# Matrix-state mixer: arithmetic between the small products and the chunk loop moved into the phase of the small products

**Profiler page.** The page is one execution under the profiler, slowest core; times in us unless marked ns, Lnnn a source line. Parts: engine busy times, 40 slices in busy tenths (PEclk is TensorE's granted clock), DMA queues, the critical chain, the costliest instruction groups (busy, mean ns, idle before and its releaser), DMA issues. The chain is left out here.

```text
span 2695.1 us, 44690 instructions
## 1 busy us (share of the span) xinstructions
PE 2286.9 (85%) x17640; PEld 2069.3 (77%) x17640; DVE 1398.3 (52%) x2524; ACT 1053.5 (39%) x1908; POOL 106.8 (4%) x108
## 2 busy tenths in 40 slices
PE   6899878999695578779997944699989897879998
PEld 6787547999693478679997944499989685549998
DVE  3353636654664733476545464666454343546645
ACT  3321625543343222255434422555344222535533
POOL 0000300000000000100000031100000000300000
PEclk8999898999797787789998976799999997989999
DMA  6631673555241000145543500345535442665552
GB/s 243 208 101 62 219 278 126 165 165 164 71 143 55 5 2 2 67 131 165 166 158 113 164 32 32 116 163 165 164 118 198 155 126 100 222 214 172 165 164 81
DMA packets 109408, 361.09 MB, mean 134 GB/s; under 512 B 12821, under 2 KB 13717, under 8 KB 105749
## 3 DMA queue, kind: packets, MB, share of 16 engines
q1 hardware_dynamic: 106900, 354.08, 39.8%
q10 hardware_dynamic: 2304, 4.20, 0.4%
HBM read 346.27 MB, written 28.61 MB: 139 GB/s over the span
## 5 line engine op out<-in xcount | busy, mean ns | idle before, releaser
L306 PE MATMUL bank<-uh,parts 128*128 128x288 f32 x1856 | 554.7, 299 | 30.2 <-DVE ul L360 30.2
L598 DVE TENSOR_TENSOR parts<-ring,parts 128x1024 fp32r<-128x1024 f32 x328 | 400.9, 1224 | 338.8 <-ACT parts L528 338.8
L307 PE MATMUL bank<-ul,parts 128*128 128x288 f32 x1856 | 550.7, 297 | 0.0
L308 PE MATMUL bank<-uh,parts 128*128 128x288 f32 x1856 | 548.8, 296 | 0.0
L528 ACT ACTIVATE parts<-ring 128x1024 fp32r<-128x1024 f32 x328 | 345.8, 1058 | 494.3 <-issue 241.7
L306 PE MATMUL bank<-hidden_high,parts 128*128 128x288 f32 x1280 | 383.1, 299 | 34.8 <-DVE hidden_low L652 34.8
L307 PE MATMUL bank<-hidden_low,parts 128*128 128x288 f32 x1280 | 381.0, 298 | 0.0
L308 PE MATMUL bank<-hidden_high,parts 128*128 128x288 f32 x1280 | 379.6, 297 | 0.0
L306 PEld LDWEIGHTS bank<-uh,parts 128*128 128x128 f32 x1856 | 351.1, 189 | 32.0 <-DVE ul L360 31.5
L308 PEld LDWEIGHTS bank<-uh,parts 128*128 128x128 f32 x1856 | 352.5, 190 | 0.0
L307 PEld LDWEIGHTS bank<-ul,parts 128*128 128x128 f32 x1856 | 351.6, 189 | 0.4
(11 more groups left out here) (529 smaller groups left out, 3364.0 us busy)
## 6 DMA issues: line engine op xcount, KB each, us to landing
ring<-in_wts SPq DMA_DIRECT2D x428, 512.0 KB, 3.5
xp<-in_cmp SPq DMA_DIRECT2D x112, 256.0 KB, 3.0
raw<-in_slc SPq DMA_DIRECT2D x64, 256.0 KB, 4.0
shared<-in_slc SPq DMA_DIRECT2D x64, 256.0 KB, 3.9
out_win_out<-in_win SPq DMA_DIRECT2D x16, 1016.0 KB
raw<-in_winT SPq DMA_DIRECT2D x8, 1024.0 KB, 7.5
shared<-in_winT SPq DMA_DIRECT2D x8, 1024.0 KB, 6.8
w<-in_w SPq DMA_DIRECT2D x2, 2048.0 KB, 8.4
```

Source lines behind the costliest of these rows:

```text
L306: pe.matmul(out, wh, src_h(k), start=(start and k == 0), stop=False)
L307: pe.matmul(out, wh, src_l(k), start=False, stop=False)
L308: mm = pe.matmul(out, wl, src_h(k), start=False, stop=(stop and k == 7))
L598: dve.tensor_tensor(parts[:, n % NHIGH, 1, :], ring(ch, first + n), parts[:, n % NHIGH, 0, :].bitcast(F32), ALU.subtract).then_inc(s["spli ...
```

**Old kernel.**

| | before |
|---|---|
| time, median of 3 runs (lowest to highest) | 2699.32 us (2698.04 to 2700.26) |
| the profiled execution's own time / its span | 2696.89 us / 2695.1 us |
| PE busy | 2286.9 us (85% of the span) |
| DVE busy | 1398.3 us (52%) |
| ACT busy | 1053.5 us (39%) |
| POOL busy | 106.8 us (4%) |
| granted PE clock, mean over the span | 0.909 of full speed |

**Reference program.**

```python
def rwkv7_mix(u, shift, S0, mu, w_r, w_k, w_v, w_o, w0, w1, w2, a0, a1, a2, g1, g2, k_k, k_a, r_k, lnx_w, lnx_b):
    ...
    xx = jnp.concatenate([shift[:, None].astype(u.dtype), u[:, :-1]], axis=1) - u
    xr, xw, xk, xv, xa, xg = (u + xx * mu[j] for j in range(6))
    r = xr @ w_r
    w_log = -jax.nn.softplus(-(w0 + jnp.tanh(xw @ w1) @ w2)) - 0.5
    k = xk @ w_k
    v = xv @ w_v
    a = jax.nn.sigmoid(a0 + (xa @ a1) @ a2)
    g = jax.nn.sigmoid(xg @ g1) @ g2
    kk = hd(k * k_k)
    kk = kk / jnp.maximum(jnp.sqrt(jnp.sum(kk * kk, axis=-1, keepdims=True)), 1e-12)
    k = k * (1 + (a - 1) * k_a)
    ...
    decay = jnp.exp(-jnp.exp(hd(w_log)))
    S, y = rwkv7_scan(S0.astype(jnp.float32), rh, decay, kh, vh, -kk, kk * hd(a))
    ...
```

**Modification.** In the phase of the large and small products DVE goes on after its last mix: it forms kk, scales and scans the decays tile by tile as ACT evicts w, clamps the sums of squares, shifts the scanned sums, and forms the products of k and a with the rate and with kk. ACT squares kk in two halves before it evicts w, and takes the inverse root before it evicts g. PE sums the squares of each head between the products of a and those of g; the banks of g are released by the clamps. The factor of the keys is written to `u` in place of `x2`. The phase that follows holds only the exponentials and the products with them; a new buffer, `rise`, and the sums' own buffer `cum` take two of the three large exponentials, so that these no longer share `x2`.

```diff
@@ -1253,6 +1253,9 @@
         k, v, a, g, w = (sb(x, [P, KT, N]) for x in ("k", "v", "a", "g", "w"))
         hl = sb("hl", [P, 4, N])
         edge = sb("edge", [P, KT, 1 + DB])
+        mcol, em, ec = sb("mcol", [P, KT, NCH]), sb("em", [P, KT, NCH]), sb("ec", [P, KT, len(SEGS)])
+        omka = sb("omka", [P, KT])
+        kk_, cum = xx, x1
         u = ch.u
         bt = lambda x: x[:, :, SEQ:N].rearrange("p k (b t) -> p k b t", b=DB)
         late = first + 27 + SLOTS
@@ -1262,7 +1265,7 @@
         norm_phase(ch, ch.h, u, f"nmix{i}")
 
         with scratch(nc, "xh", [P, 2, KT, N], F32R) as xh, scratch(nc, "xl", [P, 2, KT, N], F32R) as xl, \
-                scratch(nc, "parts", [P, 2, 2, QW], F32R) as parts, Phase(nc, "dve edged mixed x_high x_low high_made split done room stored") as s:
+                scratch(nc, "parts", [P, 2, 2, QW], F32R) as parts, Phase(nc, "dve edged mixed x_high x_low high_made split done room stored kk_made squared summed ssum scanned logged rooted") as s:
             @s["block"].sync
             def _(sp):
                 sp.wait_ge(s["edged"], 2)
@@ -1319,6 +1322,30 @@
                     for t in range(KT):
                         mix(n, t)
                 dve.wait_ge(s["mixed"], 6 * KT)
+                dve.wait_ge(s["room"], 8 + 16)
+                for t in range(KT):
+                    dve.tensor_scalar(kk_[:, t, :], k[:, t, :], ch.p("kk", t, 1), None, ALU.mult).then_inc(s["kk_made"], 1)
+                step(dve.tensor_scalar(omka[:, :], ch.p("ka"), -1.0, 1.0, ALU.mult, ALU.add))
+                dve.wait_ge(s["done"], 26)
+                for t in range(KT):
+                    dve.wait_ge(s["room"], 8 + 28 + t + 1)
+                    step(dve.tensor_scalar(w[:, t, :], w[:, t, :], -float(np.exp(-0.5)), None, ALU.mult))
+                    dve.tensor_tensor_scan(cum[:, t, :], ch.c("seg"), w[:, t, :], 0.0, ALU.mult, ALU.add).then_inc(s["scanned"], 1)
+                for t in range(KT):
+                    dve.wait_ge(s["summed"], t + 1)
+                    dve.tensor_scalar(x2[:, t, :], ch.bank[(4 + 16 + t) % 8][:, 0:N], 1e-24, None, ALU.max).then_inc(s["ssum"], 1)
+                dve.wait_ge(s["scanned"], KT)
+                pc = cum[:, :, 0:SEQ].rearrange("p k (c t) -> p k c t", c=NCH)
+                step(dve.tensor_copy(mcol[:, :, :].unsqueeze(3), pc[:, :, :, CH // 2 - 1:CH // 2]))
+                step(dve.tensor_tensor(pc, pc, mcol[:, :, :].unsqueeze(3).broadcast_to((P, KT, NCH, CH)), ALU.subtract))
+                dve.wait_ge(s["ssum"], KT)
+                for t in range(KT):
+                    dve.wait_ge(s["room"], 8 + 28 + 8 + t + 1)
+                    step(dve.tensor_scalar(u[:, t, :], a[:, t, :], ch.p("ka", t, 1), omka[:, t:t + 1], ALU.mult, ALU.add))
+                step(dve.tensor_tensor(k[:, :, :], k[:, :, :], u[:, :, :], ALU.mult))
+                dve.wait_ge(s["rooted"], 1)
+                step(dve.tensor_tensor(kk_[:, :, :], kk_[:, :, :], x2[:, :, :], ALU.mult))
+                step(dve.tensor_tensor(a[:, :, :], a[:, :, :], kk_[:, :, :], ALU.mult))
 
             @s["block"].tensor
             def _(pe):
@@ -1344,9 +1371,17 @@
                     wait_loaded(ch, pe, first + 27 + q)
                 lb = lambda j: ring(ch, first + 27 + j)
                 for n in range(3):
+                    if n == 2:
+                        for t in range(KT):
+                            pe.wait_ge(s["squared"], t // 4 + 1)
+                            pe.wait_ge(s["room"], 8 + 28 + 8 + t + 1)
+                            pe.matmul(ch.bank[(4 + 16 + t) % 8][:, 0:N], ch.c("headsum"), x2[:, t, :], start=True, stop=True).then_inc(s["summed"], 1)
                     for t in range(KT):
                         tt = 28 + 8 * n + t
-                        pe.wait_ge(s["room"], max(tt + 1, 36))
+                        if n < 2:
+                            pe.wait_ge(s["room"], max(tt + 1, 36))
+                        else:
+                            pe.wait_ge(s["ssum"], t + 1)
                         out = ch.bank[tt % 8][:, 0:N]
                         if n < 2:
                             mm = pe.matmul(out, lb(n)[0:64, t * P:(t + 1) * P], hl[0:64, n, :], start=True, stop=True)
@@ -1378,7 +1413,16 @@
                 for t, (m, f) in enumerate(((64, ACT.Tanh), (64, ACT.Copy), (128, ACT.Sigmoid), (32, ACT.Sigmoid))):
                     act.wait_ge(s["done"], 24 + t + 1)
                     act.activation(hl[0:m, t, :], ch.bank[t][0:m, 0:N], f).then_inc(s["room"], 1)
+                act.wait_ge(s["done"], 28)
+                for f in range(2):
+                    act.wait_ge(s["kk_made"], 4 * f + 4)
+                    act.activation(x2[:, 4 * f:4 * f + 4, :], kk_[:, 4 * f:4 * f + 4, :], ACT.Square).then_inc(s["squared"], 1)
                 for n, dst in enumerate((w, a, g)):
+                    if n == 2:
+                        act.wait_ge(s["ssum"], KT)
+                        act.activation(x2[:, :, :], x2[:, :, :], ACT.Ln).then_inc(s["logged"], 1)
+                        act.wait_ge(s["logged"], 1)
+                        act.activation(x2[:, :, :], x2[:, :, :], ACT.Exp, scale=-0.5).then_inc(s["rooted"], 1)
                     for t in range(KT):
                         tt = 28 + 8 * n + t
                         act.wait_ge(s["done"], tt + 1)
@@ -1388,78 +1432,34 @@
                         else:
                             act.activation(dst[:, t, :], src, ACT.Copy).then_inc(s["room"], 1)
                 act.wait_ge(s["room"], 8 + 52)
+                act.wait_ge(s["rooted"], 1)
 
         ar = sb("ar", [P, KT, 2, N])
 
-        mcol, em, ec = sb("mcol", [P, KT, NCH]), sb("em", [P, KT, NCH]), sb("ec", [P, KT, len(SEGS)])
-        omka = sb("omka", [P, KT])
-        kk_, cum = xx, x1
-        with Phase(nc, "dve squared summed ssum logged rooted cums exp1 exp2 exp3 used") as s:
+        with scratch(nc, "rise", [P, KT, N]) as rise, Phase(nc, "dve exps cum_less") as s:
             @s["block"].scalar
             def _(act):
-                act.wait_ge(s["squared"], 1)
-                act.activation(x2[:, :, :], kk_[:, :, :], ACT.Square).then_inc(s["exp1"], 1)
-                act.wait_ge(s["ssum"], 1)
-                act.activation(x2[:, :, :], x2[:, :, :], ACT.Ln).then_inc(s["logged"], 1)
-                act.wait_ge(s["logged"], 1)
-                act.activation(x2[:, :, :], x2[:, :, :], ACT.Exp, scale=-0.5).then_inc(s["rooted"], 1)
-                act.wait_ge(s["cums"], 1)
-                act.activation(em[:, :, :], mcol[:, :, :], ACT.Exp).then_inc(s["exp2"], 1)
-                act.activation(x2[:, :, :], cum[:, :, :], ACT.Exp).then_inc(s["exp2"], 1)
-                act.wait_ge(s["used"], 1)
-                act.activation(x2[:, :, :], cum[:, :, :], ACT.Exp, scale=-1.0).then_inc(s["exp3"], 1)
-                act.wait_ge(s["used"], 2)
-                act.activation(x2[:, :, :], cum[:, :, :], ACT.Exp).then_inc(s["exp3"], 1)
-
-            @s["block"].tensor
-            def _(pe):
-                pe.wait_ge(s["exp1"], 1)
-                for t in range(KT):
-                    mm = pe.matmul(ch.bank[t][:, 0:N], ch.c("headsum"), x2[:, t, :], start=True, stop=True)
-                mm.then_inc(s["summed"], 1)
+                act.activation(rise[:, :, :], cum[:, :, :], ACT.Exp).then_inc(s["exps"], 1)
+                act.activation(x2[:, :, :], cum[:, :, :], ACT.Exp, scale=-1.0).then_inc(s["exps"], 1)
+                act.wait_ge(s["cum_less"], 1)
+                act.activation(cum[:, :, :], cum[:, :, :], ACT.Exp).then_inc(s["exps"], 1)
+                act.activation(em[:, :, :], mcol[:, :, :], ACT.Exp).then_inc(s["exps"], 1)
+                act.wait_ge(s["exps"], 4)
 
             @s["block"].vector
             def _(dve):
                 step = Steps(dve, s["dve"])
-                for t in range(KT):
-                    step(dve.tensor_scalar(kk_[:, t, :], k[:, t, :], ch.p("kk", t, 1), None, ALU.mult))
-                dve.sem_inc(s["squared"], 1)
-
-                step(dve.tensor_scalar(w[:, :, :], w[:, :, :], -float(np.exp(-0.5)), None, ALU.mult))
-                for t in range(KT):
-                    step(dve.tensor_tensor_scan(cum[:, t, :], ch.c("seg"), w[:, t, :], 0.0, ALU.mult, ALU.add))
-
-                step(dve.tensor_scalar(omka[:, :], ch.p("ka"), -1.0, 1.0, ALU.mult, ALU.add))
-                dve.wait_ge(s["summed"], 1)
-
-                for t in range(KT):
-                    step(dve.tensor_scalar(x2[:, t, :], ch.bank[t][:, 0:N], 1e-24, None, ALU.max))
-                dve.sem_inc(s["ssum"], 1)
-                dve.wait_ge(s["rooted"], 1)
-                step(dve.tensor_tensor(kk_[:, :, :], kk_[:, :, :], x2[:, :, :], ALU.mult))
-                for t in range(KT):
-                    step(dve.tensor_scalar(x2[:, t, :], a[:, t, :], ch.p("ka", t, 1), omka[:, t:t + 1], ALU.mult, ALU.add))
-                step(dve.tensor_tensor(k[:, :, :], k[:, :, :], x2[:, :, :], ALU.mult))
```

(25 more changed lines are left out.)

**Outcome.** Faster: a run takes 1.2% less time than it did.

| | before | after |
|---|---|---|
| time, median of 4 runs each (lowest to highest) | 2699.68 us (2698.04 to 2700.26) | 2667.3 us (2664.46 to 2669.75) |
| ratio, 95% interval | | 0.9879 [0.9867, 0.9891] |
| the profiled execution's own time / span | 2696.89 / 2695.1 us | 2666.5 / 2664.7 us |
| first transpose of the chunk loop, from the span's start | 898.85 us | 865.20 us |
| from the end of the last mix to that transpose | 88.0 us | 53.8 us |

The kernel became 32.4 us faster (29.4 to 35.9 by the interval).

The account below looks back on a forecast made before the run. The vector engine's chain was taken to bound the stretch before the chunk loop: products phase to near 849 us, handover 2.3, exponential 2.1, operations and copies 13.4, ending near 867 instead of 897.9; saving 31 us, so 2668.5 us (2663 to 2676).

Parts of the forecast that it names:

- The work moves into the vector engine's idle time behind the last mix: Phase of the products: about half of the 58.7 us stretch of work moves into 30.59 us of vector engine idle time.
- What counts is the chain: From 822.5 us on the vector engine is the chain, priced operation by operation, ending near 849 us.
- The wait for logarithm and exponential is hidden under the shift and the key factors: Vector engine in the products phase: the 5.68 us wait is hidden under the shift and key factors.
- The gate's products come later by the clamps: Products phase: the clamps release the gate's products later; they end near 843 us, evictions near 844.5, both before 849.
- The first phase ends near 849 us, and a handover of 2.3 us follows: Products phase ends some 10 us later than before, near 849; then a 2.3 us handover between phases.
- the clamps, priced at 3.9 us: Vector engine chain in the products phase: the clamps take 3.9 us.
- scaling with scan, priced at 8.4: Vector engine chain, tile by tile: scaling and scan take 8.4 us, 6.30 of it the scan.
- shift and key factors, priced at 2.5 and 3.8: Vector engine chain: shift about 2.5 us, key factors about 3.8 us, the latter priced like the clamps.
- What follows moves forward by the same amount: Chunk loop and what follows move forward by the 31 us saved, since the loop's loads are long in place.
- The strongest way to the other side: TensorE returns at its lower clock, both chunks at half speed: up to 64 us, giving 2732 us; slower had chance 0.02.
- The number: Whole kernel: 2668.5 us, range 2663 to 2676; faster by over 0.2% had chance 0.96.

**Why the prediction was right.**

The forecast was 31 us saved ahead of the chunk loop, and 2668.5 us in all; 34.2 us were saved there, and the time went from 2699.68 to 2667.3 us. The main cause of the 32.4 us: the vector engine, whose chain of operations sets the length between the last mix and the chunk loop, stood idle there for 47.0 us and now does for 14.1 us, with the same work (40.97 us busy before, 39.73 after). This stretch, from the end of the last mix (the last vector work that both kernels do at the same place) to the first transpose of the chunk loop, shrank from 88.0 to 53.8 us, by 34.2. Lengthened again by 22.7 us, with clears of a dead buffer while TensorE stands idle, it made the kernel 22.8 us slower, so what is saved in this stretch is saved at the end, within the 4.4 us by which runs of one kernel differ there.

- *The work moves into the vector engine's idle time behind the last mix.* Right, and this is the larger part. With the move alone, and the exponentials still in their shared buffer, the stretch was 58.4 us: 29.6 of the 34.2 us. With the new buffers alone it was 83.4 us: 4.6 us. The two parts add up.
- *What counts is the chain, not the sum of the work that is moved.* Two part moves showed it, both with the new buffers. With only the chain of the inverse key lengths moved the stretch was 70.2 us, as a chain of single durations had given it ahead of the run (70.2). With only scaling, scan, shift and key factors moved it was 72.4 us, again as the chain gave it: 21 us of work and waits had been taken away, and only 15.6 us were saved. The clamps, which had waited 1.40 us for the sums behind the scan, then waited 6.67 us, although the product of k with its factor (2.56 us) had taken a part of the scan's place. So the scan is worth its time only if the sums move too.
- *The wait for logarithm and exponential is hidden under the shift and the key factors.* Right: the 5.68 us of before do not occur in the changed kernel. The exponential ends at 839.38 us, and the product that reads it starts at 842.55. The gate's products come later by the clamps, as forecast, with the last eviction at 843.56 us and the phase's end at 847.70.
- *The first phase ends near 849 us, and a handover of 2.3 us follows.* Both terms were too long by a little. The phase ended at 847.2, if the 0.5 us by which the changed kernel is late at the last mix are taken off: the clamps, priced at 3.9 us, took 2.98, now without a wait of the vector engine for itself between them, and scaling with scan, priced at 8.4, took 8.0; shift and key factors, priced at 2.5 and 3.8, took 2.5 and 3.7. The handover took 1.0 us. In the kernel before, and with the key lengths alone moved, SyncE issues four loads of 1.75 us together when the last product of the gate is done, and the next phase starts only after that, 2.3 us behind the last eviction; in the changed kernel the vector engine is still busy then and the issues are hidden. In all eight traces the next phase starts 0.95 to 1.01 us behind the last of the issues or the last operation, whichever ends later. That reading rests on the traces; the issues were not moved by themselves. These two make up the 3 us by which the stretch was saved beyond the forecast 31.
- *What follows moves forward by the same amount.* Not in each trace. In the first one the part from the first transpose to a fixed operation behind the mixer took 298.4 us where before it took 292.2, so that 6.2 of the 34.2 us were given back there; another trace of the same kernel took 292.1 us, and its time was lower by 3.8 us in the median, 2663.5. For 3.6 us of the difference the rows show the granted clock of TensorE, which stood at a mean of 0.52 in the sample stage in the one trace and at 0.65 in the other; why it rose later in the one is open. That a short stretch makes this more likely is not excluded: of the three traces in which the stretch is under 60 us two took 298.4 and 300.8 us here, of the five with a longer one none took more than 293.9. The Trainium skill, "TensorE: Matmul & The Clock Gate", Part 1: The HAM clock gate, says that the number of matmuls which a kernel runs at the lower clock at its start differs from run to run. The two traces show the like in the middle of a kernel.
- *The strongest way to the other side was a chunk loop at the lower level throughout, 2732 us.* It did not come: in the 35 us that begin 26.15 us behind the first transpose, where the forecast had read a granted clock of 0.96, the changed kernel has 0.96 too, and from the first transpose to the sample stage it took 192.2 us in one trace and 191.3 in the other, against 191.4 before. What was left of it is the 6 us of one trace.
- *The number.* That 2667.3 us came within 1.2 us of the forecast is in part luck: the stretch was shortened by 3 us more than forecast, and the first trace gave 6.2 us back behind it. Measured again, the same kernel took 2663.5 us, near the lower end of the forecast range (2663 to 2676), and was 38.3 us faster than the kernel before beside it (2701.8 us); 4.1 of these lie outside the stretch and are not explained.

**What to carry to other kernels.**

Look ahead of a phase boundary, not only behind it: an engine that waits for the end of a phase may have stood idle inside that phase while its inputs were already there, and the profile shows it as one long wait on its first line behind the boundary. Price such a move as a chain on the engine that sets the end, operation by operation, and count a piece only as far as no wait takes its place; the scan, taken from in front of a wait for the sums, made that wait 5.3 us longer here. A buffer shared by several steps of two engines costs a wait per reuse, here 2.25 us each, apart from the move.

**What the runs showed of the hardware.**

Eight clamps from PSUM took 3.90 us when each waited for a semaphore of its own engine, and 2.98 us without these waits; the eight scalings of k took 3.21 and 2.32 us. The Trainium skill, "VectorE: DVE Perf Modes", The DRAIN you can't avoid, tells of eight copies that took the same time with and without semaphores, and says beside it that a next operation that is not held back starts earlier; here the waits cost about 0.11 us an operation, and the measurement decides. The durations of single operations hardly differ, so the gain is in their overlap, as these lines of the scalings show, before and after:

```profile
L1425 DVE TENSOR_SCALAR pool<-k,par x8: 370/370/371, 841.5 to 844.3; 128x288 f32<-128x288 f32 x8
```

```profile
L1327 DVE TENSOR_SCALAR pool<-k,par x8: 365/365/370, 811.4 to 813.4; 128x288 f32<-128x288 f32 x8
```

Each takes 0.37 us in both, but they start 0.40 us apart before and 0.29 us apart after. One trace has both cases side by side: after a scaling of w, which the vector engine waits for, the scan starts 0.03 us behind its end (822.84 + 0.31 against 823.18); the scan is not waited for, and the next scaling starts 0.08 us ahead of its end (823.18 + 0.76 against 823.86).
